# Feed-forward matmuls that walk their columns in 28 orders

**Profile.** One profiled execution on the slowest core, in us unless ns is written; L12 is line 12 of the kernel. 1 busy time (PEld: TensorE's weight loads), 2 busy tenths in 40 slices (PEclk: granted clock), 3 DMA queues, 4 the chain that ended last, 5 costly groups with the idle time before them and its releaser, 6 DMA issues.

```text
span 2351.5 us, 29800 instructions
## 1 busy us (share of the span) xinstructions
PE 2328.8 (99%) x11040; PEld 1947.6 (83%) x11040; DVE 1233.5 (52%) x1467; ACT 764.4 (33%) x1045; POOL 264.5 (11%) x236
## 2 busy tenths in 40 slices
PE   9999999999999999999999999999999999999998
PEld 9988888878888888888878888888888888888887
DVE  6654443467888654444445444336437644444422
ACT  4432222244445322222222222224433222222322
POOL 3400001111333420000110000120001212000000
PEclk9999999999999999999999999999999999999999
DMA  7733333332222333333333333333232233333322
GB/s 235 215 98 95 93 97 99 95 104 69 72 71 80 99 97 92 97 98 98 98 90 90 98 98 98 97 92 107 72 99 85 86 98 99 99 98 97 92 95 92
DMA packets 400693, 234.35 MB, mean 100 GB/s; under 512 B 7692, under 2 KB 386672, under 8 KB 400624
## 3 DMA queue, kind: packets, MB, share of 16 engines
q1 hardware_dynamic: 397328, 223.37, 32.1%
q0 software_dynamic: 3280, 10.02, 1.2%
q10 hardware_dynamic: 16, 0.00, 0.0%
HBM read 227.07 MB, written 6.29 MB: 99 GB/s over the span
## 4 chain that ended last, share of the span: by engine, by line
PE 92%; DVE 4%; ACT 2%; issue 1%; DMA 1%; POOL 0%; DVEq 0%; ACTq 0%; SPq 0%; POOLq 0%
PE acc L1093 26%; PE acc L1094 26%; PE acc L1095 26%; PE acc L847 1%; PE acc L846 1%; PE acc L848 1%; ACT w_hi L1528 1%; DVE w_lo L1255 1%; PE acc L262 1%; PE acc L264 1%; PE acc L263 1%; PE mix L264 1%; PE mix L262 1%; PE mix L263 1%; DMA raw<-in_mem_w_kv_dram 1%
## 5 line engine op out<-in xcount | busy, mean ns | idle before, releaser
L1255 DVE TENSOR_TENSOR w_lo<-raw,w_hi 128x1024 fp32r<-128x1024 f32 (+1 forms) x422 | 544.9, 1294 | 636.2 <-ACT w_hi L1528 623.1
L1093 PE MATMUL acc<-h_hi,w_hi 128*128 128x512 f32 x1920 | 756.0, 394 | 7.6 <-DVE h_lo L1318 5.3
L1094 PE MATMUL acc<-h_lo,w_hi 128*128 128x512 f32 x1920 | 748.5, 390 | 0.0
L1095 PE MATMUL acc<-h_hi,w_lo 128*128 128x512 f32 x1920 | 748.4, 390 | 0.0
L1528 ACT ACTIVATE w_hi<-raw 128x1024 fp32r<-128x1024 f32 (+1 forms) x422 | 436.4, 1038 | 341.7 <-DMA raw<-in_ffn_w_out_dram 219.6
L1093 PEld LDWEIGHTS acc<-h_hi,w_hi 128*128 128x128 f32 x1920 | 361.5, 188 | 84.4 <-DVE h_lo L1318 6.6
L1094 PEld LDWEIGHTS acc<-h_lo,w_hi 128*128 128x128 f32 x1920 | 361.5, 188 | 75.4 <-issue 2.0
L1095 PEld LDWEIGHTS acc<-h_hi,w_lo 128*128 128x128 f32 x1920 | 361.2, 188 | 75.4
L1093 PE MATMUL acc<-act_hi,w_hi 128*128 128x512 f32 (+1 forms) x976 | 367.6, 377 | 1.9 <-DVE w_lo L1255 1.2
L1095 PE MATMUL acc<-act_hi,w_lo 128*128 128x512 f32 (+1 forms) x976 | 365.7, 375 | 0.0
L1094 PE MATMUL acc<-act_lo,w_hi 128*128 128x512 f32 (+1 forms) x976 | 365.7, 375 | 0.0
(11 more groups left out here) (243 smaller groups left out, 1895.0 us busy)
## 6 DMA issues: line engine op xcount, KB each, us to landing
raw<-in_ffn_w_in_dram SPq DMA_DIRECT2D x176, 512.0 KB, 3.7
raw<-in_ffn_w_out_dram SPq DMA_DIRECT2D x70, 512.0 KB, 3.4
raw<-in_hgrn_w_in_dram SPq DMA_DIRECT2D x40, 512.0 KB, 3.7
raw<-in_gmlp_w_in_dram SPq DMA_DIRECT2D x40, 512.0 KB, 3.6
raw<-in_mem_w_kv_dram SPq DMA_DIRECT2D x32, 512.0 KB, 4.4
raw<-in_gmlp_w_out_dram SPq DMA_DIRECT2D x24, 512.0 KB, 3.4
raw<-in_ffn_w_out_dram SPq DMA_DIRECT2D x24, 384.0 KB, 3.0
raw<-in_hgrn_w_out_dram SPq DMA_DIRECT2D x16, 512.0 KB, 3.4
```

The lines of the kernel that those rows point to most:

```text
L1093: pe.matmul(bank, top[:, i, :], hi, start=(start and i == 0), stop=False)
L1094: pe.matmul(bank, top[:, i, :], lo, start=False, stop=False)
L1095: m = pe.matmul(bank, rest[:, i, :], hi, start=False, stop=(stop and i == last))
L1255: dve.tensor_tensor(lane_of(w_lo, q, j)[:, 0:nkb], lane_of(raw, q, j)[:, 0:nkb], f32(lane_of(w_hi, q, j)[:, 0:nkb]), ALU.subtract).then_in ...
```

**Timings so far.**

| what | value |
|---|---|
| time, median of 2 runs | 2352.71 us (2350.76 to 2354.66) |
| the profiled execution, its time | 2353.23 us |
| the profiled execution, its span | 2351.5 us |
| granted TensorE clock, mean | 0.997 |
| PE busy | 2328.8 us, 99% of the span |
| PEld (weight load) busy | 1947.6 us, 83% |
| DVE (VectorE) busy | 1233.5 us, 52% |
| ACT (ScalarE) busy | 764.4 us, 33% |
| POOL (GpSimd) busy | 264.5 us, 11% |

**Task.**

```python
def swiglu_ffn(h, w_in, w_out):
    gate, up = jnp.split(h @ w_in, 2, axis=-1)
    return (jax.nn.silu(gate) * up) @ w_out

for i in range(DEPTH):                                   # DEPTH = 2
    x = x + 0.5 * swiglu_ffn(rmsnorm(x, ffn1_norm[i]), ffn1_w_in[i], ffn1_w_out[i])
    h = rmsnorm(x, mix_norm[i])
    ...
    x = x + jnp.concatenate([o_mix, o_mem], axis=-1) @ w_out
    x = x + 0.5 * swiglu_ffn(rmsnorm(x, ffn2_norm[i]), ffn2_w_in[i], ffn2_w_out[i])
return rmsnorm(x, final_norm)
```

**Modification.** The moving operand and the PSUM bank of a matmul are passed through a function `turn`, which rearranges the view of the 512 columns. Both are turned alike, so a result lands in the column in which it landed before. `in_order(line, (step, count), ...)` cuts the columns into lines of `line` values and visits the lines by nested loops, the outermost first; a negative step runs backwards. The first entry of `ORDERS` is the order as stored; 19 entries use lines of 16 values, six of 32, one of 64 and one of 8. Lane j of the input stage of feed-forward block n gets `ORDERS[1 + 4 n + j]`; lane g of row group r of the output stage gets `ORDERS[(12 n + 4 r + g) % 28]`. All other stages keep `as_stored`.

```diff
+def as_stored(view):
+    return view
+
+def in_order(line, *loops):
+    steps = sorted(loops, key=lambda loop: -abs(loop[0]))
+    names = {step: f"n{i}" for i, (step, _) in enumerate(steps)}
+    sizes = {names[step]: count for step, count in steps}
+    stored = " ".join(names[step] for step, _ in steps)
+    read = " ".join(names[step] for step, _ in loops)
+
+    def turn(view):
+        lines = view.rearrange(f"p ({stored} c) -> p {read} c", c=line, **sizes)
+        for d, (step, _) in enumerate(loops):
+            if step < 0:
+                lines = lines[(slice(None),) * (d + 1) + (slice(None, None, -1),)]
+        return lines
+    return turn
+
+ORDERS = (as_stored,
+          in_order(16, (-1, 32)),
+          in_order(16, (2, 16), (-1, 2)),
+          in_order(16, (4, 8), (-1, 4)),
+          in_order(16, (8, 4), (-1, 8)),
+          in_order(16, (16, 2), (-1, 16)),
+          in_order(16, (-4, 8), (1, 4)),
+          in_order(16, (-8, 4), (1, 8)),
+          in_order(16, (-16, 2), (1, 16)),
+          in_order(16, (1, 2), (2, 16)),
+          in_order(16, (-1, 2), (2, 16)),
+          in_order(16, (1, 4), (4, 8)),
+          in_order(16, (-1, 4), (4, 8)),
+          in_order(16, (1, 8), (8, 4)),
+          in_order(16, (-1, 8), (8, 4)),
+          in_order(16, (1, 16), (16, 2)),
+          in_order(16, (-1, 16), (16, 2)),
+          in_order(16, (1, 4), (-4, 8)),
+          in_order(16, (1, 8), (-8, 4)),
+          in_order(16, (-1, 16), (-16, 2)),
+          in_order(32, (2, 8), (-1, 2)),
+          in_order(32, (1, 2), (2, 8)),
+          in_order(32, (1, 4), (4, 4)),
+          in_order(32, (-1, 4), (4, 4)),
+          in_order(32, (1, 8), (8, 2)),
+          in_order(32, (-1, 8), (8, 2)),
+          in_order(64, (1, 4), (4, 2)),
+          in_order(8, (2, 32), (-1, 2)))
...
-            def unit(q, j, operands, bank, start, stop, each=None):
+            def unit(q, j, operands, bank, start, stop, each=None, turn=as_stored):
...
-                    pe.matmul(bank, top[:, i, :], hi, start=(start and i == 0), stop=False)
-                    pe.matmul(bank, top[:, i, :], lo, start=False, stop=False)
-                    m = pe.matmul(bank, rest[:, i, :], hi, start=False, stop=(stop and i == last))
+                    pe.matmul(turn(bank), top[:, i, :], turn(hi), start=(start and i == 0), stop=False)
+                    pe.matmul(turn(bank), top[:, i, :], turn(lo), start=False, stop=False)
+                    m = pe.matmul(turn(bank), rest[:, i, :], turn(hi), start=False, stop=(stop and i == last))
...
-                            in_unit(ph, s, it, j, first)
+                            in_unit(ph, s, it, j, first, ORDERS[1 + LANES * n_ffn + j])
...
                                 unit(ph.q0 + len(rows) * it + r, g, parts, acc[g][:], r == 0, r == len(rows) - 1,
-                                     each if g == 0 and (beside is not None or kind == "ffn_out") else None)
+                                     each if g == 0 and (beside is not None or kind == "ffn_out") else None,
+                                     ORDERS[(12 * n_ffn + LANES * r + g) % len(ORDERS)] if kind == "ffn_out" else as_stored)
```

More of the change, by code:

```diff
@@ L1147, in _, with in_unit @@
             h_parts = [(h_hi[:, k, :], h_lo[:, k, :]) for k in range(DB)]
-            def in_unit(ph, s, it, j, first=False):
+            def in_unit(ph, s, it, j, first=False, turn=as_stored):
                 def each(i):
@@ L1155, in in_unit @@
                 pe.wait_ge(acc_read, ph.g0 + LANES * it + j - 3)
-                unit(ph.q0 + it, j, h_parts, acc[j][:], True, True, each if first and j == 0 else None)
+                unit(ph.q0 + it, j, h_parts, acc[j][:], True, True, each if first and j == 0 else None, turn)
                 if first and j == 0:
```

**After the run.** Slower: a run takes 1.7% more time than it did.

| | time, us | ratio to before |
|---|---|---|
| before | 2352.71 (2350.76 to 2354.66, 2 runs) | 1 |
| with the 28 orders | 2393.66 (2393.14 to 2394.18, 2 runs) | 1.0174, 95% interval 1.0130 to 1.0218 |

The account below looks back on a forecast made before the run. The prediction took TensorE to bound the kernel, its matmuls busy 99% of the span. The exposed 1,318 us were replaced by 1,318 us, sum 0, so it forecast 2,353 us, range 2,325 to 2,430.

Parts of the forecast that it names:

- the chance of 0.62: Whole kernel: the chance given to a time within 2% of before; faster by over 2% had 0.12, slower 0.26.
- the other side: Turned matmuls: each jump between lines stalls one cycle, 13.3 ns a matmul, 77 us, giving 2,430 us; slower by over 2%: 0.26.
- TensorE's pace alone decides: Wherever the change acts: matmuls busy 99% of the span; no other engine's time counts unless it delays a matmul.
- The exposed work: Feed-forward matmuls, 4,224 of inputs and 1,584 of outputs: 5,808 at 0.227 us, 1,318 us exposed to the change.
- I expect the pace per column to stay ... sum 0: The 5,808 turned feed-forward matmuls: same pace in any order, 1,318 us minus 1,318 us, so 2,353 us.
- The term that was put at zero: Feed-forward matmuls: the change in their time from the new column orders, forecast as 1,318 us minus 1,318 us.

**Why the time came out this way.**

**The main cause.** The 41 us are a slower read of the moving columns wherever an order cuts the 512 columns into contiguous runs of 32 or fewer. Turning the read alone (the bank written as stored) cost the whole of it, 2394.37 us against 2354.48 (ratio 1.0169, interval 1.0152 to 1.0186); turning the write alone cost nothing, 2353.64 us (0.9996, interval 0.9986 to 1.0005); turning both with no run under 64 columns cost nothing, 2353.37 us (0.9999, interval 0.9989 to 1.0008). In the trace, lanes with runs of 16 start a matmul every 230 to 240 ns instead of every 226.7.

**The time lay in the range, by luck.** The forecast was 2,353 us with a range of 2,325 to 2,430; measured were 2,393.66. The ratio of 1.0174 is also within the 2% that had the chance of 0.62, though its interval reaches 1.0218. The mechanism behind that chance was no change at all, and a growth of 41 us clear of noise came; the range held it only because its upper end was the price of the other side.

**That TensorE's pace alone decides: right.** PE was busy 99% of the span, and its busy time grew by 39.8 us where the span grew by 39.9; VectorE, ScalarE and GpSimd stayed within about 1 us of their busy time. The exposed work was counted rightly too: 5,808 matmuls, at 0.227 us each about 1,318 us.

**The step that failed: "I expect the pace per column to stay ... sum 0".** It was argued from each column being visited once, in contiguous runs, with reads and writes turned alike. The trace of before could not bear this out: all its feed-forward matmuls read their 512 columns as stored, so it had no row on any other order. The pace stayed only in lanes with runs of 64 or more. The term that was put at zero measures 44.8 us over the lanes. The feed-forward stages grew by 3.9 us less than that, mostly because two short stretches at the lower clock, which the trace of before has there, are missing in the trace after the change.

**The other side that was named was right in kind and not in size.** It supposed that a jump stalls the stream by one cycle, 32 cycles a matmul, 77 us and 2,430 us in all. The stream does stall, on the read side, but 41 us over 5,808 matmuls are 7.1 ns or 17 cycles of 2.4 GHz each, and there is no one price for a jump: 64 runs of 8 cost 7 ns a matmul when all lines went backwards and 40 ns when neighbours were swapped, and 8 runs of 64 cost nothing.

**At the lower clock the loss was absent.** In a kernel whose lanes read lines of 8, 16, 32 and 64 columns, the granted clock was 0.50 (the level of 1.2 GHz) for 3.4 us while a lane read its eights backwards. Below are the window's row (us, busy us of PE, PEld, DVE, ACT and POOL, granted clock, DMA share, GB/s) and two matmuls of PE's timeline, seven steps apart; then the same of the kernel before, which reads as stored, six steps apart:

```profile
113.60:116.90 3.30, 3.30 (x9) 2.58 (x8) 0.47 (x1) 2.10 (x2) 3.13 (x4) 0.50 0.33 122
...
113.63 0.63 PE L1126 MATMUL acc<-h_lo,w_hi 128*128 128x512 f32 x1
...
116.62 0.56 PE L1127 MATMUL acc<-h_hi,w_lo 128*128 128x512 f32 x1
...
109.90:113.20 3.30, 3.30 (x8) 2.63 (x9) 1.40 (x2) 3.03 (x5) 2.61 (x4) 0.50 0.61 214
...
110.38 0.63 PE L1094 MATMUL acc<-h_lo,w_hi 128*128 128x512 f32 x1
...
112.94 0.53 PE L1094 MATMUL acc<-h_lo,w_hi 128*128 128x512 f32 x1
```

Both start a matmul every 427 ns, which is 512 cycles of 1.2 GHz, one for each column. At the full clock the eights backwards took 233.3 ns and the stored order 226.7, 560 and 544 cycles of 2.4 GHz. So the loss is no fixed number of TensorE's cycles for a run. It looks as if the read falls behind only at the higher clock, but this rests on eight matmuls of one run and was not tested further.

**Reads dear, writes free.** Reads in runs of 32 to 128 bytes cost 3 to 40 ns a matmul, and writes in the same runs nothing. The Trainium skill, "Advanced Engine Details and Errata", section "Memory Cachelines", has it the other way round: SBUF accesses run at full performance while they hit the same 16-byte line, two hits being enough, and any non-contiguous pattern in PSUM slows matmuls significantly. All runs here hold at least 8 neighbouring values of four bytes and start at multiples of 32 bytes within the row, so each 16-byte line of it is hit four times in a row. The measurement disagrees with both statements, and it decides. The free writes do fit the section's next sentence on PSUM, which asks only that every two consecutive elements be contiguous.

**What stays open.** Why the kinds differ was not tried: the same run length and the same loop sizes gave 243 and 267 ns (eights with the halves interleaved and with neighbours swapped), so the sequence of addresses matters and not the shape of the loops alone. Nor is the sequence all: one lane with one order took 230.0 ns a matmul in the first turn of its loop and 233.3 in the second, so something besides the order plays a part, perhaps what ran just before. Where in the read the time goes, and whether the weight loads that run beside the matmuls have a share in it, was not tried. Nor was it tried whether the limit of 64 is one of columns or of bytes, as all of these matmuls read four-byte values; nor where between 32 and 64 it lies.

**What to carry to other kernels.**

Where TensorE's pace sets the time, let the moving operand stream in long contiguous runs: here runs of 64 or more columns of four bytes were free in every order tried (up to 228 ns a matmul just behind a lane of shorter runs), and shorter ones cost 1.5 to 18% of a matmul at the full clock. If a layout has to be permuted, do it on the side that writes the bank, where runs of 8 to 32 columns cost nothing. A trace that holds one access pattern says nothing on another; a lane per pattern in one kernel prices many at once.

**What the runs showed of the hardware.**

- A matmul of 512 columns took 226.7 ns from start to start as stored, 544 cycles of 2.4 GHz; the priced orders often lie on round numbers above it, 560 (233.3 ns), 576 (240.0 ns) and 640 (266.7 ns).
- Backwards is no price in itself: lines of 64 backwards ran at 226.7 ns, lines of 16 backwards at 233.3.
- The pace has a memory, though not always: behind a lane of short runs, a lane with runs of 64 took nine steps of 231 ns on average before it came back to 226.7. In the kernel with the 28 orders, such lanes and lanes as stored took from none to ten.
- At a granted clock of 0.50, eights backwards and the stored order both took 427 ns a matmul, 512 cycles of 1.2 GHz.
